# Rotation by partition shuffle, another slot order at the end of the state-space stage, and an earlier slab half in the input projection

## The diff under test

It has three parts.

1. Rotation: the 21 TensorE products with the matrices `rotg`, and the four VectorE instructions that made these, are gone. VectorE's `stream_shuffle` swaps the 16-partition halves of every 32 partitions of the unit into bank 5; the sign is in the sine table, and the swapped gain is in the multiplication by it.
2. State-space stage: the reads (slot 11, second direction) and (slot 12, second direction) go to banks 1 and 2. VectorE finishes chunks (`finished`) at the end of a slot up to slot 12, not at its start, and takes the low half of the first output slab at the end of slot 11; ScalarE squares (`squared`) at the end of a slot up to slot 11. The second output chunk waits for all reads to be added.
3. Input projection: the high half of the odd slab of the next turn is made before the two last silus of this turn, not after them at the start of the next turn.

```diff
@@ -38,7 +38,6 @@
 C_UB = 256
 C_IND = 384
 C_BLK = 416
-C_ROT = 544
 C_LATER = 672
 C_EARLIER = 800
 C_DIAG = 928
@@ -68,6 +67,7 @@
 V_MQR = 207
 V_MKN = 208
 V_MKR = 209
+V_SWAP = 232
 V_LAM = 376
 V_TAP = 256
 SMALL = 512 + 96 + 2
@@ -92,13 +92,6 @@
                 out[16 * d + 8 * g + h, C_IND + 16 * g + 8 * d + h] = out[32 + 16 * d + 8 * g + h, C_IND + 16 * g + 8 * d + h] = 1.0
     out[:, C_BLK:C_BLK + P] = (i[:, None] // 64) == (i[None, :] // 64)
 
-    rot = np.zeros((P, P), np.float32)
-    for r in range(P):
-        if r % 32 < 16:
-            rot[r + 16, r] = -1.0
-        else:
-            rot[r - 16, r] = 1.0
-    out[:, C_ROT:C_ROT + P] = rot
     out[:, C_LATER:C_LATER + P] = i[:, None] > i[None, :]
     out[:, C_EARLIER:C_EARLIER + P] = i[:, None] < i[None, :]
     out[:, C_DIAG:C_DIAG + P] = (i[:, None] // BS) == (i[None, :] // BS)
@@ -109,7 +102,7 @@
         pos = (t // GRID_W if axis == 0 else t % GRID_W).astype(np.float32)
         ang = pos * inv[r % 16]
         out[r, C_COS:C_COS + LAT] = np.cos(ang)
-        out[r, C_SIN:C_SIN + LAT] = np.sin(ang)
+        out[r, C_SIN:C_SIN + LAT] = np.sin(ang) if r % 32 >= 16 else -np.sin(ang)
     return out
 
 
@@ -199,6 +192,7 @@
     for col, src in ((V_DAQ, a["da_q_norm"]), (V_DAK, a["da_k_norm"]),
                      (V_MQR, a["mla_q_norm"][:, P:P + 64]), (V_MKR, a["mla_k_norm"][:, P:P + 64])):
         put(col, np.concatenate([src.reshape(-1)] * 2))
+        put(V_SWAP + (V_DAQ, V_DAK, V_MQR, V_MKR).index(col), np.concatenate([src.reshape(-1)] * 2)[np.arange(P) ^ 16])
     for k in range(CONV_K):
         put(V_TAP + P * (k // 3) + 36 * (k % 3), a["ev_conv_w"][0, k])
     v[0:64, V_LAM:V_LAM + 4] = a["da_lambda"][0].T
@@ -309,7 +303,6 @@
         gcol = gone[:, 0:30 * 48].rearrange("p (x t n) -> p x t n", x=5, t=NT)
         bet = gone[:, 30 * 48:32 * 48].rearrange("p (t n) -> p t n", t=NT)
         dts = gone[:, 32 * 48:36 * 48].rearrange("p (t n) -> p t n", t=NT)
-        rotg = gone[:, 0:4 * P].rearrange("p (r n) -> p r n", r=4)
         usin, ucos = gone[:, 4 * P:4 * P + LAT], gone[:, 4 * P + LAT:4 * P + 2 * LAT]
         ps = whole.enter_context(nc.psum_tensor("ps", [P, 8, 512], f32))
 
@@ -318,7 +311,6 @@
         gbias, alog, pick = bias48[:, 0:48], bias48[:, 48:96], bias48[:, 96:98]
         modl, modc = mod[:, 0, :], mod[:, 1, :]
         blk = cst[:, C_BLK:C_BLK + P]
-        rot = cst[:, C_ROT:C_ROT + P]
         cos, sin = cst[:, C_COS:C_COS + LAT], cst[:, C_SIN:C_SIN + LAT]
         tri = (cst[:, C_UF:C_UF + P], cst[:, C_UB:C_UB + P])
 
@@ -644,7 +636,7 @@
             if s0 == 0:
                 slab_ready(pe, n0 + k, 0)
                 if k:
-                    pe.wait_ge(sig("sd_m"), past("sd_m") + 24)
+                    pe.wait_ge(sig("ss_acc"), past("ss_acc") + 20)
                 else:
                     pe.wait_ge(sig("ss_ln"), past("ss_ln") + 7)
                     pe.wait_ge(sig("sd_gm"), past("sd_gm") + 24)
@@ -973,6 +965,20 @@
         FILL = {(13, 0): 2, (13, 1): 4, (14, 0): 6}
         FINS = [(g, c) for slot in sorted(SFIN) for g, c in SFIN[slot]]
 
+        def read_bank(slot, d):
+
+            return slot - 10 if d and slot >= 11 else 5
+
+        def read_free(slot, d):
+
+            if (slot, d) == (11, 1):
+                return "sd_gm", past("sd_gm") + 4 * NT
+            if (slot, d) == (12, 1):
+                return "sd_m", past("sd_m") + 4 * NT
+            g, k = SUNITS[slot]
+            n = READS.index((g, k, d)) - (slot == 12)
+            return "ss_acc", past("ss_acc") + n
+
         def sum_bank(n):
 
             return 0 if n < 7 else (4, 6)[n % 2]
@@ -1054,9 +1060,10 @@
                 n = READS.index((g, k, d))
                 pe.wait_ge(sig("ss_s"), past("ss_s") + UPDATES.index((g, k - 1, d)) + 1)
                 if n:
-                    pe.wait_ge(sig("ss_acc"), past("ss_acc") + n)
+                    name, count = read_free(slot, d)
+                    pe.wait_ge(sig(name), count)
                 for j in range(4):
-                    ins = nc.tensor.matmul(ps[:, 5, j * P:(j + 1) * P], hst[g][d][:, j * P:(j + 1) * P], sC[g][:, tc], start=True, stop=True)
+                    ins = nc.tensor.matmul(ps[:, read_bank(slot, d), j * P:(j + 1) * P], hst[g][d][:, j * P:(j + 1) * P], sC[g][:, tc], start=True, stop=True)
                 ins.then_inc(sig("ss_ch"), 1)
 
             def spread(slot, d):
@@ -1142,7 +1149,6 @@
                                            (16, 8, LAT, P, V_MQN, None), (24, 4, LAT, 64, V_MQR, 2), (28, 8, T, P, V_MKN, None)):
             for m in range(n):
                 UNITS.append((first + m, w, span, gain, r, sum(x[4] is not None for x in UNITS)))
-        ROTATING = (V_DAQ, V_DAK, V_MQR, V_MKR)
 
 
 
@@ -1220,14 +1226,6 @@
                 return
             w, e, z = chunk_width(x), STORED.index(x) if kind == "unit" else 0, SQUARES.index(x)
             span = UNITS[m][2] if kind == "unit" else P
-            if kind == "unit" and UNITS[m][4] is not None:
-                _, _, _, _, r, rv = UNITS[m]
-                if rv == 0:
-                    pe.wait_ge(sig("un_mat"), 4)
-                pe.wait_ge(sig("un_raw"), m + 1)
-                if rv:
-                    pe.wait_ge(sig("un_sin"), rv)
-                nc.tensor.matmul(ps[:, 5, :], rotg[:, r, :], ebuf[e % 4][:, 0:LAT], start=True, stop=True).then_inc(sig("un_rot"), 1)
             pe.wait_ge(sig(f"gemm_evac{cc}"), use + 2)
             first, last = (True, True) if kind == "unit" else (m in (0, 4), m in (3, 5))
             if first:
@@ -1561,8 +1559,6 @@
                 act.dma_start(scr_p[:, ds(m, 1), 512:T], obuf[cc][:, 514:770].unsqueeze(1)).then_inc(sig(f"store{cc}"), 16)
 
             def conv_body(i, gates=None):
-                if not gates:
-                    hi_slab(act, n0 + 1, i, before=4 * i + c0)
                 copy_out(i, 0, 0)
                 if gates:
                     gates()
@@ -1575,6 +1571,7 @@
                 copy_out(i, 1, 0)
                 silu_out(i, 0, 1)
                 copy_out(i, 1, 1)
+                hi_slab(act, n0 + 3, i, before=4 * i + c0 + 4)
                 silu_out(i, 1, 0)
                 silu_out(i, 1, 1)
             act.wait_ge(sig("edges"), 6)
@@ -1582,9 +1579,9 @@
             with act.Fori(1, 9) as i:
                 conv_body(i)
 
-            def gate_body(i, last):
+            def gate_body(i, last, taken=False):
                 for jj in range(2):
-                    if not (last and jj == 1):
+                    if not (last and jj == 1) and not (taken and jj == 0):
                         hi_slab(act, n0 + 18 + jj + 1, i, before=4 * i + c0 + 36 + 2 * jj)
                     for cc in range(2):
                         if last and jj == 1 and cc == 1:
@@ -1599,7 +1596,8 @@
                         m = 4 * i + 2 * jj + cc + 36
                         act.dma_start(scr_p[:, ds(m, 1), 0:512], obuf[cc][:, 0:512].unsqueeze(1)).then_inc(sig(f"store{cc}"), 16)
                         act.dma_start(scr_p[:, ds(m, 1), 512:T], obuf[cc][:, 512:T].unsqueeze(1)).then_inc(sig(f"store{cc}"), 16)
-            loop(act, 4, gate_body)
+            gate_body(0, False, True)
+            loop(act, 4, gate_body, 1)
 
         def act_deltanet(act, g):
 
@@ -1833,7 +1831,7 @@
                     if i == 13:
                         mixed_high(4 + y)
                 spread(i + 1, 0)
-                for y, x in enumerate(SFIN.get(i, ())):
+                for y, x in enumerate(SFIN.get(i, ()) if i > 11 else ()):
                     squared(x)
                     if i == 13:
                         mixed_high(6 + y)
@@ -1843,6 +1841,8 @@
                 if i + 1 < 2 * NT:
                     decay(i + 1, 1)
                 spread(i + 1, 1)
+                for x in SFIN.get(i, ()) if i <= 11 else ():
+                    squared(x)
             act.wait_ge(sig("ss_t"), past("ss_t") + 20)
             act.wait_ge(sig("ss_ch"), past("ss_ch") + 20)
             for c in range(8, 16):
@@ -2702,9 +2702,10 @@
                 n = READS.index((g, k, d))
                 dve.wait_ge(sig("ss_ch"), past("ss_ch") + n + 1)
                 dve.wait_ge(sig("ss_ec"), past("ss_ec") + n + 1)
-                nc.vector.tensor_tensor(ps[:, 5, :], ps[:, 5, :], ecs[n % 2][:, :], ALU.mult).then_inc(sig("ss_t"), 1)
+                b = read_bank(slot, d)
+                nc.vector.tensor_tensor(ps[:, b, :], ps[:, b, :], ecs[n % 2][:, :], ALU.mult).then_inc(sig("ss_t"), 1)
                 dve.wait_ge(sig("ss_t"), past("ss_t") + n + 1)
-                joined(g, c, 5, "ss_acc", n)
+                joined(g, c, b, "ss_acc", n)
 
             def grown(slot, d):
 
@@ -2762,12 +2763,10 @@
             for i in range(-1, max(SFIN) + 3):
                 if i + 2 < 2 * NT:
                     kept(i + 2)
-                for y, x in enumerate(SFIN.get(i - 2, ())):
+                for y, x in enumerate(SFIN.get(i - 2, ()) if i > 12 else ()):
```

(17 more changed lines are left out.)

## The program it belongs to

```python
def rms_norm(x, g):
    y = xf * lax.rsqrt(jnp.mean(xf * xf, axis=-1, keepdims=True) + EPS)
    return (y * g.astype(jnp.float32)).astype(x.dtype)

def centred_depthwise_conv_silu(u, w, b):
    y = lax.conv_general_dilated(u, w[:, None, :], ..., feature_group_count=u.shape[-1])
    return jax.nn.silu(y + b)

def apply_axial_rope(x, cos, sin):
    xr1, xr2, xc1, xc2 = jnp.split(x.astype(jnp.float32), 4, axis=-1)
    x1 = jnp.concatenate([xr1, xc1], axis=-1)
    x2 = jnp.concatenate([xr2, xc2], axis=-1)
    ...
    y1 = x1 * c - x2 * s
    y2 = x2 * c + x1 * s

def ssd_scan(x, dt, a, bm, cm, state0):
    def body(h, xs):
        ...
        y = jnp.einsum("blsgr,bsgrp->blgrp", mix, xdt) + jnp.einsum("blgn,bgrnp->blgrp", cc, h) * jnp.exp(cum)[..., None]
        h = h * jnp.exp(cum[:, -1])[..., None, None] + jnp.einsum("blgn,blgrp->bgrnp", bc, xdt * jnp.exp(cum[:, -1:] - cum)[..., None])
        return h, y

# even layer: p = h @ w_in; u = centred_depthwise_conv_silu(p[..., :EV_CONV], conv_w, conv_b)
# odd layer:  dk = rms_norm(dk, da_k_norm); dk = apply_axial_rope(dk, *rope[0]), and so for dq, q_rope and kr
```

## Where the time went without the edit

| engine | busy us | share of the span |
|---|---|---|
| TensorE | 2657.4 | 93% |
| VectorE | 1327.5 | 46% |
| ScalarE | 1088.4 | 38% |
| GpSimd | 894.9 | 31% |

### One profiled run, no edit

One profiled execution on the slowest core, in us unless ns is written; L12 is line 12 of the kernel. 1 busy time (PEld: TensorE's weight loads), 2 busy tenths in 40 slices (PEclk: granted clock), 3 DMA queues, 4 the chain that ended last, 5 costly groups with the idle time before them and its releaser, 6 DMA issues.

```text
span 2864.9 us, 41511 instructions
## 1 busy us (share of the span) xinstructions
PE 2657.4 (93%) x15904; PEld 2191.3 (76%) x15904; DVE 1327.5 (46%) x2089; ACT 1088.4 (38%) x1891; POOL 894.9 (31%) x413
## 2 busy tenths in 40 slices
PE   7999999777679799999999999999989998899999
PEld 5888888675665588888888876889766665788887
DVE  4877784565757632344334344221566662311111
ACT  4444422546366432321221234342656665322221
POOL 2222222534436412223222223122311106334443
PEclk9999999888789899999999999999999998999999
DMA  7344454103020131232332322213532201222222
GB/s 275 112 132 132 132 188 168 67 24 122 24 89 1 43 127 53 94 127 98 124 129 95 115 77 85 96 63 104 183 127 68 68 21 59 88 79 98 103 88 88
DMA packets 111712, 284.16 MB, mean 99 GB/s; under 512 B 10320, under 2 KB 37456, under 8 KB 110160
## 3 DMA queue, kind: packets, MB, share of 16 engines
q1 hardware_dynamic: 89536, 235.50, 24.2%
q10 hardware_dynamic: 22032, 46.67, 4.6%
HBM read 238.22 MB, written 43.91 MB: 98 GB/s over the span
## 4 chain that ended last, share of the span: by engine, by line
PE 70%; issue 14%; DVE 8%; ACT 4%; POOL 3%; DMA 1%; ACTq 0%; SPq 0%; POOLq 0%; DVEq 0%
PE ps L546 16%; PE ps L547 16%; PE ps L548 16%; PE ps L1332 3%; PE ps L1287 2%; POOL Wl L525 2%; PE ps L1318 2%; PE ps L1296 2%; PE ps L1240 1%; PE ps L1030 1%; DVE ps L2563 1%; DVE Vall L2567 1%; PE ps L1211 1%; PE ps L1212 1%; PE ps L1213 1%
## 5 line engine op out<-in xcount | busy, mean ns | idle before, releaser
L525 POOL TENSOR_TENSOR Wl<-raws,Wh 128x2048 fp32r<-128x2048 f32 (+3 forms) x138 | 593.7, 4302 | 1429.0 <-ACT Wh L519 1429.0
L546 PE MATMUL ps<-Hh,Wh 128*128 128x512 f32 (+1 forms) x1792 | 623.5, 348 | 20.7 <-POOL Wl L525 15.9
L547 PE MATMUL ps<-Hl,Wh 128*128 128x512 f32 (+1 forms) x1792 | 615.7, 344 | 0.0
L548 PE MATMUL ps<-Hh,Wl 128*128 128x512 f32 (+1 forms) x1792 | 609.9, 340 | 0.0
L546 PEld LDWEIGHTS ps<-Hh,Wh 128*128 128x128 f32 x1792 | 340.6, 190 | 71.4 <-issue 24.0
L547 PEld LDWEIGHTS ps<-Hl,Wh 128*128 128x128 f32 x1792 | 340.5, 190 | 40.8 <-issue 2.9
L548 PEld LDWEIGHTS ps<-Hh,Wl 128*128 128x128 f32 x1792 | 339.0, 189 | 42.4
L519 ACT ACTIVATE Wh<-raws 128x2048 fp32r<-128x2048 f32 (+3 forms) x140 | 247.5, 1768 | 238.8 <-PE ps L548 197.1
L2493 DVE SCALAR_TENSOR_TENSOR ybuf<-ubuf,vec,ybuf 128x770 f32<-128x770 f32 x144 | 204.2, 1418 | 57.2 <-ACT ybuf L1550 41.9
L2878 DVE TENSOR_TENSOR hdb<-sgb,ps 128x768 f32<-128x768 f32 (+1 forms) x44 | 36.1, 821 | 365.5 <-PE ps L548 365.5
L2801 DVE SCALAR_TENSOR_TENSOR xT<-ps,mod,xT 128x512 f32 (+1 forms) x82 | 52.2, 663 | 311.3 <-PE ps L548 310.9
(11 more groups left out here) (399 smaller groups left out, 5150.3 us busy)
## 6 DMA issues: line engine op xcount, KB each, us to landing
raws<-in_slabs SPq DMA_DIRECT2D x234, 512.0 KB, 4.1
adl<-in_ada ACTq DMA_DIRECT2D x48, 512.0 KB, 3.8
ada<-in_ada SPq DMA_DIRECT2D x32, 512.0 KB, 4.4
chunks<-obuf ACTq DMA_DIRECT2D x52, 256.0 KB, 3.3
ada<-in_ada SPq DMA_DIRECT2D x8, 1024.0 KB, 4.8
chunks<-obuf ACTq DMA_DIRECT2D x52, 128.0 KB, 3.2
chunks<-ebuf SPq DMA_DIRECT2D x17, 384.0 KB, 2.6
raws<-in_slabs SPq DMA_DIRECT2D x16, 384.0 KB, 3.7
```

The lines of the kernel that those rows point to most:

```text
L525: nc.gpsimd.tensor_tensor(Wl[n % 2][:, 0:w], raw[n % 2][:, 0:w], Wh[n % 2][:, 0:w].bitcast(f32), ALU.subtract).then_inc(sig("slab_lo"), 1)
L546: nc.tensor.matmul(o, lhs(c)[0], rhs(c, t0, t1)[0], start=(s == 0), stop=False)
L547: nc.tensor.matmul(o, lhs(c)[0], rhs(c, t0, t1)[1], start=False, stop=False)
L548: last = nc.tensor.matmul(o, lhs(c)[1], rhs(c, t0, t1)[0], start=False, stop=(s == k - 1))
```

## Expected

The prediction took TensorE to bound the kernel where the change acts. Its terms, 13 + 8 + 18 + 7 + 1 = 47 us, were taken as 44, giving 2821 us, range 2808 to 2839.

## Measured

The edit saved 1.0% of the run time.

| | before | after |
|---|---|---|
| median time, us | 2864.97 (2862.68 to 2867.93) | 2835.58 (2835.25 to 2836.88) |
| span of the profiled execution, us | 2864.9 | 2835.1 |
| mean granted clock | 0.962 | 0.962 |
| TensorE busy, us | 2657.4 | 2639.3 |
| VectorE busy, us | 1327.5 | 1391.1 |

The ratio is 0.9898, 95% interval 0.9881 to 0.9915: 29.4 us faster. The prediction said 44 us. TensorE is busy 18.1 us less, and VectorE 63.6 us more.

A forecast was written before the change was run, and what follows sets the result against it.

The forecast's parts named there:

- That TensorE bounds the kernel: Where the change acts, TensorE is busy over 90% of the span; only its work, idle time and clock count.
- The input projection: In its loop, TensorE's 14.6 us of waits for GpSimd's low slab half shrink by an earlier high half: 13 us.
- The state-space stage: At its end, bank 5 waits of 19.3 us shrink by slot 11's own bank and the moved slab half: 8 us.
- The rotation's 21 products: In the rotation, 21 products leave TensorE at about 0.9 us each: about 18 us.
- the slack of 5 us per unit on VectorE: In the rotation, VectorE, busy 22.4 of 50 us, has about 5 us spare per unit, keeping shuffles off the path.
- The wait for the rotation matrices and the low clock behind it: Before the rotation, TensorE's wait of 6.8 us goes, and some low clock behind it: counted as 7 + 1 us.
- The rival, a slow shuffle: In the rotation, shuffles of some 7 us make TensorE wait over 2 us in 21 units: 2870 us; slower 0.03.
- less 3: Over the whole kernel, 44 us taken instead of the summed 47 us, for what other waits take back.

## Looking back

### Why the prediction was right in its direction and too large in its size

The change makes the kernel 29.4 us faster (ratio 0.9898, interval 0.9881 to 0.9915). The time, 2835.6 us, lies within the range of 2808 to 2839 us, near its upper end. The likeliest value, 2821 us, promised 44 us, a half more than came. The main cause of the gain is work and idle time taken from TensorE in three places: 12.7 us from the rotating products, 9.0 us from another order of VectorE's and ScalarE's work and two more banks in the state-space stage, 6.6 us from the earlier slab half. Each part alone, put into the kernel before, measured 15.2, 8.6 and 6.0 us, 29.8 in sum. Two steps failed in the same way, the waits for the slab and the wait for the rotation matrices: a wait was counted as gone with its named cause, while another engine stood just behind. That the time lies in the range at all owes something to its width of 31 us.

**That TensorE bounds the kernel: right.** It is busy 93% of the span before and after, and the time fell by 29.8 us in the trace, 18.1 of it TensorE's busy time.

**The input projection, forecast at 13 us: it gave 6.6.** This is the largest miss. The step that failed was that TensorE's waits for the slab, 14.6 us, end when the slab comes in time. The waits for the slab do go. But in the loop (a turn is two slabs, four chunks) a ring through VectorE is the next limit: 4 chunks of 4 taps of the convolution, the modulation's sums, and a wait for ScalarE's first tap. TensorE now waits 8.8 us in 7 waits for ScalarE's copy of a chunk, which stands behind a silu, which waits for VectorE. The turn fell by 0.33 us only, from 35.33 to 35.00, while TensorE's own work is 33.7 us (35.0 less 8.8 over 7). With one of VectorE's four taps cut to 2 columns the turn fell to 33.6 us, these waits were gone, and the kernel took 2822.5 us. What remained as gain is mostly a single place, the step from the loop to the slabs behind it, whose chunks aren't convolved: between ScalarE's copies of the second and the third of these chunks, 12.35 us passed before (392.60 to 404.95) and 7.78 after (389.41 to 397.19), 4.6 us less.

Why the turn changes so little when the odd slab's high half is made earlier can be read in VectorE's and GpSimd's timelines. One turn before, around the start of a turn (start, duration, instruction, idle time before it):

```profile
212.69 4.58 POOL L525 TENSOR_TENSOR Wl<-raws,Wh 128x2048 fp32r<-128x2048 f32 x1 [17.01 <-ACT Wh L519]
```

```profile
214.59 7.00 DVE L2493 SCALAR_TENSOR_TENSOR ybuf<-ubuf,vec,ybuf 128x770 f32<-128x770 f32 x4 [5.21 <-ACT ybuf L1550]
```

and after:

```profile
200.71 5.17 POOL L517 TENSOR_TENSOR Wl<-raws,Wh 128x2048 fp32r<-128x2048 f32 x1 [6.85 <-ACT Wh L511]
```

```profile
186.03 8.65 DVE L2493 SCALAR_TENSOR_TENSOR ybuf<-ubuf,vec,ybuf 128x770 f32<-128x770 f32 x4
...
201.62 4.28 DVE L2409 TENSOR_TENSOR mod<-macc,vec 128x2 f32 x1 [0.16 <-DVE ps L2405]
...
214.93 4.52 DVE L2493 SCALAR_TENSOR_TENSOR ybuf<-ubuf,vec,ybuf 128x770 f32<-128x770 f32 x4 [3.40 <-ACT ybuf L1548]
```

Four taps take 4.52 us undisturbed and, in both kernels, about 8.65 us beside GpSimd's low half of the even slab, which the change leaves in its place. And the tiny sum of 2 columns, 0.16 us elsewhere, took 4.28 us: it began 0.9 us into GpSimd's instruction and ended with it, at 205.9 us. Before, the odd slab's low half began in VectorE's idle time of 5.21 us and cost it about 2.5 us (7.00 less 4.52); after, it falls into VectorE's work and costs 4.1 us (4.28 less 0.16). So 1.6 us of the 1.8 us that the shorter idle time gives (5.21 to 3.40) are paid back. The Trainium skill, page "SBUF — State Buffer", section "Who interferes with whom", says that a VectorE instruction with two inputs in SBUF contends with a GpSimd instruction that reads SBUF, and that their shared ports are an exclusive lock; the trace agrees, 0.16 against 4.28 us. That VectorE's work is in the ring that sets the turn is shown by the run with the shortened tap; that this collision eats the shorter idle time is read from the timelines and wasn't tried apart.

**The state-space stage, forecast at 8 us: it gave 9.0.** Right in size. TensorE's waits until VectorE had added an earlier read of the state fell from 19.3 to 2.7 us. VectorE was idle 14.5 of 30 us before 990 us, with a granted clock of 0.72; in the 30 us that answer to them after, 937 to 967 us, it is idle 6.8 us and the clock is at its full level, 1.00. These are the two stretches (length, then busy us of TensorE, its weight loads, VectorE, ScalarE, GpSimd, then the clock), before and after:

```profile
960.00:990.00 30.00, 18.70 (x94) 12.97 (x94) 15.49 (x31) 4.98 (x10) 9.61 (x9) 0.72 0.00 1
```

```profile
937.00:967.00 30.00, 29.55 (x180) 19.28 (x178) 23.23 (x53) 15.32 (x35) 17.05 (x16) 1.00 0.11 37
```

The reason given led with a bank of its own for the second read of slot 11, and with the slab's low half; that the size came out is partly luck. With all reads in one bank again and the new order kept, the stage lost 3.4 us, so the order is worth about 5.6. Nor was the order only VectorE's. Ahead of the longest wait, 8.0 us, VectorE itself was idle for 7.3 us, waiting for ScalarE, whose instruction stood behind a square that waited for GpSimd. In the kernel before:

```profile
975.48 0.63 ACT L1770 ACTIVATE ssq<-xT 128x512 f32<-128x512 f32 x1 [4.57 <-POOL xT L2244]
976.02 0.58 ACT L1762 ACTIVATE ps<-ps 128x512 f32<-128x512 f32 x1
976.63 0.69 DVE L2680 TENSOR_TENSOR GM<-GM,ps 128x512 f32<-128x512 f32 x1 [7.30 <-ACT ps L1762]
...
982.71 2.04 PE L1059 MATMUL ps<-raws,hst 128*128 128x128 f32 x8 [7.99 <-DVE xT L2688]
```

The change moves this square to the end of its slot too, and how the 5.6 us divide between the two engines wasn't tried. Nor is all kept: the stage is 14.3 us ahead at the last product within a chunk and 9.0 us at the end of the output projection. From 967 to 982 us VectorE is busy 14.2 of 15 us with the last reads, a slab's low half and the low halves of the mixed chunks; TensorE waits 5.4 us for it there, and its clock is 0.72.

**The rotation's 21 products, forecast at 18 us: they gave 12.7.** The price of a product, 0.9 us, was read rightly. The sums of squares of two neighbouring units start 7.21 us apart before and 6.35 after, 0.86 us less. Here are the first three sums before:

```profile
1735.05 1.53 PE L1240 MATMUL ps<-usq,cst 128*128 128x512 f32 x2
...
1742.73 1.02 PE L1240 MATMUL ps<-usq,cst 128*128 128x512 f32 x2
...
1749.94 1.02 PE L1240 MATMUL ps<-usq,cst 128*128 128x512 f32 x2
```

and after:

```profile
1715.19 2.07 PE L1238 MATMUL ps<-usq,cst 128*128 128x512 f32 x2 [6.49 <-ACT usq L2064]
...
1724.43 1.02 PE L1238 MATMUL ps<-usq,cst 128*128 128x512 f32 x2
...
1730.78 1.02 PE L1238 MATMUL ps<-usq,cst 128*128 128x512 f32 x2
```

The first 16 products gave 12.8 us, with what the low clock told below took, and the 17th 0.8; over the last four 0.9 us were lost. The step that failed was the slack of 5 us per unit on VectorE, on which the shuffles were to stay off the path: it was read where a chunk has 8 contractions (products summed over the model's width), and even there VectorE's 22.4 busy us of 50, at 7.2 us per unit, leave 4.0 and not 5. An up-projected chunk has 4 contractions. For it TensorE needs 3.6 us per chunk, and VectorE's square and five instructions of the rotation 4.25 us. So it is VectorE's square that TensorE waits for, 3.4 us in 4 waits, as much as four products of 0.86 us had to give. In the kernel after:

```profile
2001.59 1.13 PE L1238 MATMUL ps<-usq,cst 128*128 128x512 f32 x2 [0.28 <-DVE usq L2911]
...
2005.11 0.68 DVE L2911 TENSOR_TENSOR usq<-ps,ebuf 128x512 f32<-128x512 f32 x1
2005.72 0.01 DVE L2924 LOAD_MASK_SELECT ps<-ebuf  x1
2005.72 0.69 DVE L2924 STREAM_SHUFFLE ps<-ebuf 128x512 f32<-128x512 f32 x1
2005.85 1.13 PE L1238 MATMUL ps<-usq,cst 128*128 128x512 f32 x2 [1.03 <-DVE usq L2911]
2006.51 0.75 DVE L2928 SCALAR_TENSOR_TENSOR gone<-ps,vec,cst 128x512 f32<-128x512 f32 x1
```

The sums of two units start 4.26 us apart: VectorE's time, not TensorE's.

**The wait for the rotation matrices and the low clock behind it, forecast at 7 + 1 us: the wait gave 0.3 us and the clock cost some.** Before, the first product waited 6.8 us for VectorE's matrices. After, the first sum waits 6.5 us for ScalarE's square of the same unit. Both stood behind the norm of the context tokens, which ended at the same moment. With only the matrices made earlier, the products kept, the wait was 6.1 us for ScalarE's copy, and the time 2863.9 us against 2865.3 (ratio 0.9992, interval 0.9982 to 1.0001). The timeline before shows it without any run: ScalarE took the first unit only at 1731.73 us and squared it at 1732.20, less than 1 us ahead of the product at 1733.18.

```profile
1731.73 0.58 ACT L2054 ACTIVATE ebuf<-ps 128x512 f32<-128x512 f32 x1
1732.20 0.59 ACT L2064 ACTIVATE usq<-ps 128x512 f32<-128x512 f32 x1
...
1732.26 0.87 DVE L2957 TENSOR_SCALAR gone<-cst,vec 128x128 f32<-128x128 f32 x4
...
1733.18 2.08 PE L1230 MATMUL ps<-ebuf,gone 128*128 128x512 f32 x2 [6.82 <-DVE gone L2957]
```

Behind the wait TensorE works at its half level, a granted clock of 0.50: for 3.5 us before, until 1736.65, and for 6.0 us after, until 1721.23. So the first two sums are 9.24 us apart after, where the 7.68 us of before, less a product, leave 6.8: 2.4 us of the products' gain went there. That the change does this is not shown. Over the eight kernels the half level lasted 3.5, 3.6, 3.8 and 6.0 us with the products on TensorE, and 4.3, 6.0, 6.0 and 6.1 without them.

**The rival, a slow shuffle: not so.** A shuffle of 128x512 from SBUF to PSUM took 0.69 us, as long as the other VectorE instructions on such a tile (0.68 to 0.75 us). The Trainium skill, page "VectorE: DVE Perf Modes", section "Rules for kernel authors", gives about 2400 ns for any permutation of 32x2048; by its columns a quarter of that, 600 ns, would be the estimate, and the trace has 689 ns.

Step by step: forecast 13 + 8 + 18 + 7 + 1 = 47 us, less 3; measured 6.6 for the slab, 9.0 for the state-space stage and 12.7 for the rotation with its wait and clock (12.8 + 0.8 - 0.9), 28.3 us in all. The trace's 29.8 us also hold 1.1 us ahead of the first change and 1.0 us between the input projection and the state-space stage, less 0.6 us elsewhere, where the kernels don't differ.

### What to carry to other kernels

A wait in the profile names the one that came last, not the one behind it. Before a wait is counted as gain, read when the next input of the same instruction was ready: 6.8 us for the matrices were worth nothing, since ScalarE's copy came only 1 us earlier. For a loop, put each engine's work of a turn beside TensorE's (33.7 us) and add the waits in its ring: the one through VectorE, busy 29.5 us and else waiting for ScalarE, stood at 35.0 us, so the earlier slab took the turn only from 35.33 us to there. Take the slack of a helper engine at the shortest chunks that use it, not at the first. And before an idle engine's order is blamed, read what it waited for: VectorE's 7.3 us idle in the state-space stage ended with ScalarE.

### What the runs showed of the hardware

- A VectorE instruction over 2 columns, 0.16 us alone, took 4.28 us beside GpSimd's tensor_tensor of 128x2048 (5.17 us), and four taps of 4.52 us took 8.65: both lost 4.1 us, whatever their size.
- STREAM_SHUFFLE of 128x512 float32 into PSUM: 689 ns, the load of its mask 13 ns, 21 times with a spread of 8 ns.
- A float32 product of 128x128 by 128x512 on TensorE shows as two records of 592 ns that overlap, and costs its neighbours 0.86 us at the full clock (7.21 against 6.35 us per unit) and 1.87 us at a granted clock of 0.50.
- After a wait of 6.1 to 6.9 us TensorE's granted clock was 0.50 for 3.5 to 6.1 us, at the same place of eight kernels.
